# A sigmoid of one constant column behind ScalarE's high copy of u in each mixer block

## What was changed

One activation is added per block, ten in all: a sigmoid over one column of a constant tile, written to a scratch column that nothing reads before it is overwritten. It has no semaphore to wait for and signals none.

```diff
                 act.wait_ge(sem["conv_done"], (n + 1) * 6)
                 wait_past(act, sem["gate_done"], n * 12)
                 copy(u_h[:], u[:]).then_inc(sem["u_h_ready"], 1)
+                nc.scalar.activation(soft[:, 7, 0:1], eps[:], ACT.Sigmoid)
                 for m in range(4):
                     d, is_i = divmod(m, 2)
                     col = block_col[slot][:, 1 + 2 * is_i + d:2 + 2 * is_i + d]
```

## The program it belongs to

```python
def rglru_coeffs(u, w_a, b_a, w_x, b_x, lam):
    ub = u.reshape(bsz, length, RG_BLOCKS, RG_BLOCK)
    r = jax.nn.sigmoid(jnp.einsum('blnc,ncd->blnd', ub, w_a).reshape(bsz, length, D_RNN) + b_a)
    i = jax.nn.sigmoid(jnp.einsum('blnc,ncd->blnd', ub, w_x).reshape(bsz, length, D_RNN) + b_x)
    log_a = -RG_C * r * jax.nn.softplus(-lam)
    b = jnp.sqrt(-jnp.expm1(2.0 * log_a)) * (i * u)
    return log_a, b
...
for d, reverse in enumerate(DIRECTIONS):
    la_l, b_l = rglru_coeffs(u_lat, w_a[d], b_a[d], w_x[d], b_x[d], lam[d])
    y_lat = y_lat + diag_scan(jnp.exp(la_l), b_l, h_end, reverse)
out_lat = (jax.nn.gelu(g_lat) * y_lat).astype(h_lat.dtype) @ w_out
```

## Where the time went without the edit

| what | value |
|---|---|
| time, median of 3 runs | 1784.28 us (1783.72 to 1786.41) |
| profiled execution, its own time | 1784.54 us |
| span of the profiled execution | 1782.4 us |
| TensorE matmul busy | 1610.7 us (90%) |
| DVE busy | 1391.7 us (78%) |
| ACT busy | 1222.2 us (69%) |
| chain that ended last, by engine | PE 84%, DVE 9%, ACT 3% |

### Its profile

One profiled execution on the slowest core, in us unless ns is written; L12 is line 12 of the kernel. 1 busy time (PEld: TensorE's weight loads), 2 busy tenths in 40 slices (PEclk: granted clock), 3 DMA queues, 4 the chain that ended last, 5 costly groups with the idle time before them and its releaser, 6 DMA issues.

```text
span 1782.4 us, 21010 instructions
## 1 busy us (share of the span) xinstructions
PE 1610.7 (90%) x7524; PEld 1321.7 (74%) x7524; DVE 1391.7 (78%) x1044; ACT 1222.2 (69%) x1138; POOL 213.3 (12%) x129
## 2 busy tenths in 40 slices
PE   4999999997896049999999999999999999999992
PEld 1777777776785038888888888888888888888872
DVE  2677887789312958998988988988988988988982
ACT  3688788875324138787787787787787778777752
POOL 0400000003000500101101101011011011011010
PEclk6999999998997569999999999999999999999996
DMA  9223433434566039999999999999999999999945
GB/s 347 80 92 122 154 112 124 155 106 131 201 231 282 0 122 372 361 405 381 374 405 377 378 401 369 388 393 371 401 381 371 402 378 368 402 386 365 397 176 212
DMA packets 106448, 511.25 MB, mean 287 GB/s; under 512 B 10362, under 2 KB 36632, under 8 KB 55200
## 3 DMA queue, kind: packets, MB, share of 16 engines
q1 hardware_dynamic: 98912, 483.33, 69.7%
q0 software_dynamic: 7488, 27.27, 5.6%
HBM read 479.10 MB, written 31.46 MB: 286 GB/s over the span
## 4 chain that ended last, share of the span: by engine, by line
PE 84%; DVE 9%; ACT 3%; SPq 2%; DMA 1%; issue 1%; POOL 0%; ACTq 0%; DVEq 0%; POOLq 0%
PE psum L1281 13%; PE psum L1283 13%; PE psum L1289 13%; PE psum L1333 7%; PE psum L1335 7%; PE psum L1340 7%; PE psum L1082 5%; PE psum L1084 5%; PE psum L1083 5%; PE psum L1320 2%; PE psum L1190 2%; PE psum L1191 2%; PE psum L1192 2%; SPq L276 1%; DVE top_id L994 1%; DVE top_val L992 1%
## 5 line engine op out<-in xcount | busy, mean ns | idle before, releaser
L1007 DVE TENSOR_TENSOR part_l<-raw,part_h 128x2048 fp32r<-128x2048 f32 x378 | 844.0, 2285 | 71.6 <-ACT part_h L517 70.1
L517 ACT ACTIVATE part_h<-raw 128x2048 fp32r<-128x2048 f32 x384 | 720.8, 1917 | 158.1 <-PE psum L1289 82.4
L1281 PE MATMUL psum<-part_h,xgT_h 128*128 128x512 f32 x1024 | 284.5, 395 | 4.6 <-DVE xgT_l L1032 4.6
L1283 PE MATMUL psum<-part_h,xgT_l 128*128 128x512 f32 x1024 | 280.0, 390 | 0.0
L1289 PE MATMUL psum<-part_l,xgT_h 128*128 128x512 f32 x1024 | 279.9, 390 | 0.0
L1283 PEld LDWEIGHTS psum<-part_h,xgT_l 128*128 128x128 f32 x1024 | 192.8, 188 | 40.8
L1289 PEld LDWEIGHTS psum<-part_l,xgT_h 128*128 128x128 f32 x1024 | 192.6, 188 | 40.7
L1281 PEld LDWEIGHTS psum<-part_h,xgT_h 128*128 128x128 f32 x1024 | 189.6, 189 | 41.7 <-DVE xgT_l L1032 5.0
L1333 PE MATMUL psum<-part_h,hidT_h 128*128 128x512 f32 x512 | 158.7, 391 | 1.4 <-DVE hidT_l L1019 1.4
L1335 PE MATMUL psum<-part_h,hidT_l 128*128 128x512 f32 x512 | 158.5, 391 | 0.0
L1340 PE MATMUL psum<-part_l,hidT_h 128*128 128x512 f32 x512 | 137.2, 390 | 0.0
(11 more groups left out here) (213 smaller groups left out, 2318.4 us busy)
## 6 DMA issues: line engine op xcount, KB each, us to landing
raw<-in_exp_w_gate_dram SPq DMA_DIRECT2D x128, 1024.0 KB, 6.7
raw<-in_exp_w_up_dram SPq DMA_DIRECT2D x128, 1024.0 KB, 6.3
raw<-in_exp_w_down_dram SPq DMA_DIRECT2D x128, 1024.0 KB, 8.7
ada_piece<-in_ada_w_dram SPq DMA_DIRECT2D x16, 1024.0 KB, 6.6
ada_buf<-in_ada_w_dram SPq DMA_DIRECT2D x8, 1024.0 KB, 12.9
u_raw<-in_a_w_in_dram SPq DMA_DIRECT2D x10, 512.0 KB, 3.8
g_raw<-in_a_w_in_dram SPq DMA_DIRECT2D x10, 512.0 KB, 8.6
y_scr<-y_h POOLq DMA_DIRECT2D x10, 512.0 KB, 3.8
```

Source lines behind the costliest of these rows:

```text
L517: return nc.scalar.activation(dst, src, ACT.Identity)
L1007: v.tensor_tensor(part_l[slot][:], raw[slot][:], part_h[high][:].bitcast(F32), ALU.subtract).then_inc(sem["part_l_ready"], 1)
L1281: mm(dst, xgT_h[slot][:, i, :], wh[:, f, :], start=(i == 0), stop=False)
L1283: mm(dst, xgT_l[slot][:, i, :], wh[:, f, :], start=False, stop=False)
```

## Expected

TensorE was taken to bound the mixer blocks, with the sigmoid table's load in its chain in eight of them. 8 x 1.28 = 10.2 us off 1784.3 us gave 1774.1 us, range 1771.5 to 1777.5 us.

## On the chip

Faster: a run takes 0.59% less time than it did.

The changed kernel took 1774.52 us (median of 4 runs, 1773.42 to 1775.55) beside 1784.99 us of the kernel before in the same comparison. The ratio is 0.9941, with a 95% interval of 0.9928 to 0.9953: faster by 10.5 us, and by the interval between 8.4 and 12.9 us (0.0047 and 0.0072 of 1784.99). Lines of the kernel behind the change have moved by one, so that L585 of before is L586 here.

What follows compares the result with a forecast made beforehand.

Steps and rivals of the forecast that it cites:

- The path: Mixer blocks 1 to 8: TensorE sets the 35.1 us period and stops once per block, with the 1.28 us load in its chain.
- Where the load goes: ACT, blocks 1 to 8: the new sigmoid draws the 1.28 us load right behind u's high copy, into idle time.
- The size: Mixer blocks 1 to 8: eight loads of 1.28 us leave the chain, 10.2 us in all, off every later stage.
- No second limit: Behind the sigmoids ACT's whole row moves forward with TensorE, and DVE waits for ACT; no other limit within 1.3 us.
- Blocks 0 and 9: Block 0's load is already free and block 9's is off the chain, which DVE carries: no gain in either.
- The other side: Load stays behind the wait, or falls ahead of the copy, 1.28 us a block, about 1794 us; chance of slower 0.02.

## Review

### Why the prediction was right

The measured cause, outright: in eight of the ten mixer blocks the sigmoid table's load, 1.28 us, stood between TensorE's first gate product and the sigmoid that had to empty its bank, and TensorE stood still for it. The added sigmoid takes the load to a place where ACT is idle. With the change the kernel took 1774.52 us beside 1784.99 us; with the load freed by dropping one of the two waits ahead of the first sigmoid, and no sigmoid added, 1773.70 us beside 1784.58 us.

- **The path.** It was said that TensorE bounds the mixer blocks and stops in each for the load. The summed waits bear this out: from 100 to 390 us its weight loads waited eight times for the first sigmoid, 10.3 us in all, and after the change not at all. The period of a block went from 35.2 to 33.9 us.
- **Where the load goes.** It was expected right behind ACT's copy of u's high part, ahead of the wait for TensorE, as block 0 already had it. It starts there, 0.02 us after the copy. With an Identity in place of the added sigmoid the load stayed behind the wait and the time was 1784.95 us, so the table and not the extra instruction is the cause. The Trainium skill, in "ScalarE: Activation LUTs", section "Table sets: the hidden batching unit", says that identity is in every table set; the trace agrees, since no load stands ahead of that Identity.
- **The size.** Eight loads of 1.28 us make 10.2 us; the measured difference was 10.5 us (8.4 to 12.9), and the first product of the experts started 10.17 us earlier. That the predicted 1774.1 us and the measured 1774.52 us lie so close is in part chance, since four executions of the changed kernel alone span 2.1 us. With the sigmoid in four of the eight blocks the gain was 4.4 us (2.7 to 6.2). The Trainium skill's "ScalarE: Activation LUTs", section "What ACT_TABLE_LOAD costs", gives 1283 ns for the load and some 1380 ns for a drain besides, 2.66 us per switch; an estimate from that page's figure would have the eight blocks gain 21 us. The load's 1283 ns agrees with the trace, where it is the mean of the ten loads. No drain shows here: the load starts 0.02 us behind the copy, the next activation 1.29 us later, and the gain is that of the load alone. The measurement decides.
- **No second limit.** ACT's row behind the sigmoids was to move forward as a whole, and DVE with it. It did: TensorE is busy 290.0 of the 290 us from 100 to 390 us, where it was 281.2 us before.
- **Blocks 0 and 9.** Nothing was expected of them. With the sigmoid in these two alone the kernel took 1784.99 us, ratio 1.0001. In block 9 the load stood behind the wait as well, after 4.75 us of idle time, but the chain runs over DVE there, before and after the change. ACT does its sigmoids earlier with the change, and its next table load then waits longer: 2.21 us in place of 0.96 us.
- **The other side.** The load could have stayed behind the wait or fallen ahead of the copy, for up to 1794 us. All ten loads of the sigmoid table came to lie on the added sigmoid's line, with 0.2 us of idle time ahead of them in all, where it had been 46.6 us.

What was not seen beforehand is why block 0 differed from the others; block 0 was only taken as proof that a free load works. The reason is the number of waits. Ahead of the first sigmoid block 0 writes one and the other nine blocks two. In the built program the sigmoid carries one of the two, and the other, the one for TensorE's product, is an instruction of its own with the load behind it. With the one that isn't for TensorE dropped, and no sigmoid added, the load was free in all ten blocks (0.2 us of idle time ahead of them in all) and the kernel took 1773.70 us, so the added sigmoid is not needed.

### What to carry to other kernels

Look at what ended the idle time before a table load: where it is the same wait that the activation behind it needs, and the chain runs through that activation, the load costs its full length each time, and a tiny activation of the same table set ahead of the wait takes it away. Dropping a wait that the engine has already passed may do the same without an extra instruction. What it is worth is the number of times that the load stands in the chain, times its length, and not the number of loads: here eight of ten.

### What the runs showed besides

- In the kernel that drops one wait and adds no sigmoid, the first sigmoid of block 3 started 0.88 us after TensorE's first gate pass had started (183.24 to 184.12 us); in the changed kernel, with the added sigmoid and two waits, 0.94 us (183.41 to 184.35 us). The mixer ended 0.6 us earlier with one wait (427.54 against 428.14 us), some 0.07 us per block. That the second wait itself costs this was not tested alone, and the times of the two kernels, 1773.70 and 1774.52 us in separate comparisons, don't show it.
- The lead at the end of the mixer isn't kept to the tenth: the kernel that drops a wait began the experts at 640.76 us, 213.2 us behind the end of its mixer, the changed kernel at 640.17 us, 212.0 us behind it. So a gain of less than about 1 us in the mixer is hard to read from the whole time.
